# A weight tile's lo half in four POOL operations of 256 columns instead of one of 1024

## What was changed

The subtraction that makes a tile's lo half is issued in four operations, each over a quarter of the columns. Only the last one signals TensorE. The first tile of the stream, whose lo half was made in two operations of 512 columns already, is as it was.

```diff
                 e.wait_ge(raw_loaded[s], 16 * (t // SLOTS) + 16)
                 e.wait_ge(hi_ready[s], 16 * (t // SLOTS) + (16 if s else 0))
-                e.tensor_tensor(wlo[:, s, :], raw[:, s, :], whi[:, s, :].bitcast(F32),
-                                ALU.subtract).then_inc(lo_ready, 1)
+                for q in range(4):
+                    cut = slice(256 * q, 256 * q + 256)
+                    low = e.tensor_tensor(wlo[:, s, cut], raw[:, s, cut], whi[:, s, cut].bitcast(F32), ALU.subtract)
+                low.then_inc(lo_ready, 1)
                 if t + LOOK < TILES:
                     cast(t + LOOK)
```

## The computation

```python
def first_block(...):
    h = h + hgrn2_mixer(rmsnorm(h, hgrn_norm[l]), ...)          # q, f, i, g, o: 1024 x 1024 each
    h = h + sq_relu_mlp(rmsnorm(h, mlp_norm[l]), up, down)      # square(relu(x @ up)) @ down, 4096 wide
    k_nope, k_rope, v = shared_mla_kv(h, ...)
    h = h + mla_mixer(...)                                      # 16 heads
    h = h + sq_relu_mlp(...)
    return rmsnorm(h, final_norm)

def second_block(x, ...):
    proj = rmsnorm_2(x, norm_mix) @ w_in
    att = dsa_attention(...)          # 16 heads over selected keys
    y = ssd_scan(...)                 # state space, chunks of 128
    merged = sigmoid(g_att) * y_att + sigmoid(g_ssm) * y_ssm
    x = x + merged @ w_out
    x = x + (silu(gate) * val) @ w_ffn_down
    return rmsnorm_2(x, norm_final)
```

## Where the time went without the edit

| | before |
|---|---|
| median of 3 runs | 2534.12 us |
| time of the profiled execution | 2532.07 us |
| its span | 2530.2 us |
| PE busy | 2452.8 us (97%) |
| PEld busy | 1967.8 us (78%) |
| DVE busy | 1536.5 us (61%) |
| ACT busy | 689.0 us (27%) |
| POOL busy | 1135.1 us (45%) |
| mean granted TensorE clock, share of full | 0.994 |

### Profiler output for the unedited kernel

The page is one execution under the profiler, slowest core; times in us unless marked ns, Lnnn a source line. Parts: engine busy times, 40 slices in busy tenths (PEclk is TensorE's granted clock), DMA queues, the critical chain, the costliest instruction groups (busy, mean ns, idle before and its releaser), DMA issues.

```text
span 2530.2 us, 30245 instructions
## 1 busy us (share of the span) xinstructions
PE 2452.8 (97%) x11271; PEld 1967.8 (78%) x11271; DVE 1536.5 (61%) x2130; ACT 689.0 (27%) x1383; POOL 1135.1 (45%) x760
## 2 busy tenths in 40 slices
PE   8889999999989999999999999999999999999997
PEld 7778888888767778888888677777767777888886
DVE  6874665365655644654656794656655786777711
ACT  3113531021244431200212313333322542322201
POOL 4334455555532225555555344333333335555554
PEclk9999999999999999999999999999999999999999
DMA  6334456565642225556565465555555546655554
GB/s 208 117 117 149 151 190 198 187 197 190 200 142 81 91 88 196 191 191 199 184 216 183 134 211 183 175 167 175 166 179 179 189 135 204 194 190 198 187 196 166
DMA packets 147862, 436.28 MB, mean 172 GB/s; under 512 B 14560, under 2 KB 14736, under 8 KB 147728
## 3 DMA queue, kind: packets, MB, share of 16 engines
q1 hardware_dynamic: 64752, 200.29, 26.5%
q0 software_dynamic: 64176, 198.73, 22.2%
q10 hardware_dynamic: 18800, 35.47, 4.2%
HBM read 415.27 MB, written 16.80 MB: 171 GB/s over the span
## 4 chain that ended last, share of the span: by engine, by line
PE 41%; issue 29%; POOL 23%; DVE 5%; DVEq 1%; ACT 1%; DMA 0%; POOLq 0%; SPq 0%; ACTq 0%
POOL w_lo L431 19%; PE bank L488 11%; PE bank L491 11%; PE bank L490 11%; POOL w_hi L404 5%; PE bank L1205 1%; PE bank L1199 1%; DVE mla_probs L2565 1%; PE bank L737 1%; PE bank L1227 1%; DVEq L2089 1%; PE bank L817 1%; DVE hgrn_keys L2086 1%; PE bank L820 1%; PE bank L819 1%
## 5 line engine op out<-in xcount | busy, mean ns | idle before, releaser
L431 POOL TENSOR_TENSOR w_lo<-w_raw,w_hi 128x1024 fp32r<-128x1024 f32 x375 | 902.2, 2406 | 8.0
L404 POOL DMA_DIRECT2D w_hi<-stream x375 | 227.1, 606 | 1361.5 <-PE bank L488 1199.7
L488 PE MATMUL bank<-x_hi,w_hi 128*128 128x512 f32 x1464 | 586.6, 401 | 12.9 <-DVE x_lo L2005 5.3
L491 PE MATMUL bank<-x_hi,w_lo 128*128 128x512 f32 x1464 | 572.4, 391 | 0.0
L490 PE MATMUL bank<-x_lo,w_hi 128*128 128x512 f32 x1464 | 571.8, 391 | 0.0
L488 PEld LDWEIGHTS bank<-x_hi,w_hi 128*128 128x128 f32 x1464 | 276.0, 189 | 87.2 <-issue 18.1
L491 PEld LDWEIGHTS bank<-x_hi,w_lo 128*128 128x128 f32 x1464 | 275.8, 188 | 59.5
L490 PEld LDWEIGHTS bank<-x_lo,w_hi 128*128 128x128 f32 x1464 | 276.3, 189 | 56.3 <-issue 2.2
L2197 DVE TENSOR_TENSOR relu_sq<-relu 128x512 f32<-128x512 f32 x64 | 179.1, 2798 | 98.5 <-ACT relu L1530 98.5
L488 PE MATMUL bank<-hidden_hi,w_hi 128*128 128x512 f32 x512 | 199.2, 389 | 0.0
L490 PE MATMUL bank<-hidden_lo,w_hi 128*128 128x512 f32 x512 | 199.2, 389 | 0.0
(11 more groups left out here) (449 smaller groups left out, 4372.5 us busy)
## 6 DMA issues: line engine op xcount, KB each, us to landing
w_hi<-stream POOLq DMA_DIRECT2D x375, 512.0 KB, 4.7
w_raw<-stream SPq DMA_DIRECT2D x375, 512.0 KB, 3.7
projections<-spill_out ACTq DMA_DIRECT2D x56, 256.0 KB, 2.0
ssm_x<-projections ACTq DMA_DIRECT2D x4, 1024.0 KB, 8.0
gate_tiles<-projections ACTq DMA_DIRECT2D x16, 256.0 KB, 3.3
ssm_z<-projections ACTq DMA_DIRECT2D x16, 256.0 KB, 3.3
residual<-x_in SPq DMA_DIRECT2D x4, 512.0 KB, 6.6
toeplitz<-bias_by_distance POOLq DMA_DIRECT2D x4, 512.0 KB, 7.0
```

The costliest lines, as they stand in the source:

```text
L404: e.dma_start(in_slot(whi, t % SLOTS, o), in_stream(o)).then_inc(hi_ready[t % SLOTS], 16)
L431: e.tensor_tensor(wlo[:, s, :], raw[:, s, :], whi[:, s, :].bitcast(F32), ALU.subtract).then_inc(lo_ready, 1)
L488: mm = e.matmul(out, wh, rh, start=first, stop=False)
L491: return e.matmul(out, wl, rh, start=False, stop=last)
```

## Measured

The edit hardly moved the run time (+0.46%).

The changed kernel takes 2544.74 us (median of 7 runs, 2541.58 to 2549.76); the kernel before took 2533.04 us beside it (7 runs). The ratio is 1.0046, 95% interval 1.0035 to 1.0058: slower by 11.7 us. The span of the profiled execution went from 2530.2 to 2543.0 us.

A forecast was written before the change was run, and what follows sets the result against it. TensorE, busy 97% of the span, was taken as the limit in most of the kernel; shorter VectorE waits less some 1 us of new POOL waits were summed to 4.5 us gained, so 2529.6 us, range 2522 to 2538.

The forecast's parts named there:

- The step that failed: VectorE's SBUF operations that meet POOL's lo operation: let in at a shorter operation's end, waiting at most 0.8 us, not 2.4.
- The strongest case against the forecast: VectorE let in only after POOL's fourth operation: 0.74 us longer each, some 6 us lost, 2540 us; chance of slower 0.17.
- The waits for POOL: TensorE's new waits for POOL's lo halves, put at some 1 us and taken off the gain.
- a tile has 5.4 us and POOL needs 3.7: POOL's step per tile of 24 matmuls grows from 3.0 to 3.7 us, still 1.7 us under the tile's 5.4 us.
- Four operations were put at 3.15 us: POOL's lo half as four operations of 256 columns: 0.79 us each, 3.15 us together, against one of 2.41 us.
- POOL's load: POOL's total busy time grows by 0.28 ms, off the critical path.
- The forecast's own terms: Returns of 1.5 us at x_lo, 1.5 HGRN chain, 2 mla_probs, 1 elsewhere, less 1 for POOL waits; stated sum 4.5 us.
- the 1.5 us forecast at x_lo: TensorE's 5.3 us wait for VectorE's x_lo: 1.5 us of it returns.
- The gain forecast at mla_probs: TensorE's 5.2 us wait for VectorE's mla_probs: 2 us of it returns.
- the 1.5 us forecast for the HGRN chain: TensorE's waits for hgrn_queries (6.8 us) and behind level_keys, fed by hgrn_keys (7.1 us): 1.5 us returns.

## Looking back

### Why the prediction was wrong

Slower by 11.7 us (2544.74 against 2533.04 us) where 4.5 us faster was forecast. **The main cause is that four POOL operations finish the lo half later than one, and mostly do not let VectorE in between.** TensorE's waits for lo halves rose from 3.7 to 11.2 us, and its waits for VectorE's mla_probs from 5.2 to 8.0 us. These two make 10.3 of the 12.8 us between the spans of the two profiles. They came back with a signal on each of the four (10.9 and 8.0 us). Where only the first 16 tiles had four operations they were 3.7 and 5.2 us as before, and the kernel took 2528.64 us.

**The step that failed** was "if a shorter operation lets VectorE in at its end, such a wait falls from up to 2.4 to at most 0.8 us". The four follow with no gap (0.73 us each, with records that overlap a little, and 2.81 us together), and VectorE is mostly let in only after the fourth. The square of the MLP met the group and took 3.12 us on average instead of 2.80. An mla_probs of 128 columns that met it took 3.27 us instead of 2.87, and TensorE's wait behind such operations rose by the same 0.40 us by which the group is longer, mostly from 0.83 to 1.22 us. The strongest case against the forecast named this mechanism and priced it at 6 us over the kernel before, with each met operation 0.74 us longer. The 0.74 us was 0.40, and the sum was low all the same, because it had the waits for VectorE alone and not those for POOL.

That it is the close following rests on one run, and two more bound it. With a drain between the four, VectorE came in (1.24 us for the square). With a signal on each of the four it did not, and the kernel took 2548.41 us. With one whole operation and three one-column ones behind it, VectorE came in at the end of the whole one, so close following alone is not enough. What makes a following operation with 256 columns hold VectorE off, and one with a single column not, was not isolated.

The SBUF page of the Trainium skill ("SBUF — State Buffer", section "SBUF: two separate sides") says that VectorE and GpSimd share a port pair, that a VectorE operation with two SBUF inputs (as the square has) and a GpSimd operation that reads SBUF exclude each other there, that whichever starts first has the pair for the whole instruction, and that the other is blocked fully. The trace agrees on the block (a 0.69 us operation took 3.74 us). It does not agree that one instruction is the unit: VectorE was held through four. Nor does the recorded start tell who has the pair: that square had begun 0.37 us before POOL's first operation.

**The waits for POOL were priced at 1 us and cost 7.5.** That a tile has 5.4 us and POOL needs 3.7 was true of whole tiles in a steady stage and is why 359 of 375 tiles cost nothing. Three kinds of tile were missed:
- At the changes of stage VectorE has one SBUF operation after another. Where its sum or x_lo operation had begun 0.38 to 0.47 us ahead of POOL's first, the engines took turns, each POOL operation with VectorE beside it took 1.2 us, and the lo half took up to 4.65 us. Eight TensorE waits, 5.2 us, stand behind such groups. With one operation again on 33 tiles there, and four elsewhere, the waits were gone (one of the eight lay at the start and one just behind those tiles) and the kernel took 2540.3 us, 8.2 us over the kernel before instead of 11.7; the two ratios' intervals overlap (1.0021 to 1.0052 and 1.0035 to 1.0058).
- Where TensorE uses only a part of a tile, it takes the next after 3.9 us, and POOL sets the pace: two waits of 0.95 us each became 1.32 and 1.34 us.
- Where POOL itself began late with no wait that the profile names, an existing wait grew from 0.58 to 0.99 us.

**The lo operation was sized too long, and this did not help.** Four operations were put at 3.15 us, from 1326 ns for 512 columns with a fixed part of 0.25 us. They took 2.81 us: behind another operation the fixed part is 0.13 us, a third of the 0.40 us by which the group grew. POOL's load was never the point. With 1125 further one-column operations behind the signal the kernel took 2533.36 us (ratio 0.9995 to 1.0014). The forecast's own terms, 1.5, 1.5, 2 and 1 us less 1 us, add to 5.0 us and not to 4.5; next to a miss of 15 us this is nothing.

**A gain at the start is there, but not shown to be the one forecast.** With four operations on the first 16 tiles alone the kernel was 3.4 us faster (0.9981, interval 0.9969 to 0.9994); its mean clock was 0.9939 against 0.9933, an estimated 1.5 of the 3.4 us. TensorE's wait for the first x_lo fell from 5.3 to 2.1 us in the profile of the changed kernel, but the profile of that run, with the same operations there, has 2.9 us for x_lo and 3.6 us for x_squares, more than the 5.3. So the 1.5 us forecast at x_lo is not borne out. The gain forecast at mla_probs became a loss of 2.8 us. At hgrn_queries, part of the 1.5 us forecast for the HGRN chain, nothing moved (6.8 us): a lo operation met VectorE's chain ahead of it both before (2.72 us for one hgrn_keys) and after (turns of 0.71 to 0.94 us).

**The clock** does not explain the sum, though it moves whole stages in a pair of profiles. It was at half for 32 us of the profile before and 37 us of the one after, 2.2 us of the 12.8. These are windows of the kernel before (busy us by engine in the order PE, PEld, DVE, ACT, POOL; the third number from the end is the granted share of TensorE's clock):

```profile
0.00:130.00 130.00, 114.92 (x547) 95.85 (x548) 98.06 (x178) 33.91 (x66) 51.24 (x38) 0.95 0.53 166
...
700.00:780.00 80.00, 69.83 (x324) 52.58 (x323) 47.48 (x81) 37.26 (x83) 23.77 (x16) 1.00 0.37 119
```

And of the changed kernel:

```profile
0.00:130.00 130.00, 118.79 (x594) 98.85 (x595) 98.34 (x195) 36.78 (x72) 67.46 (x88) 1.00 0.54 174
...
700.00:780.00 80.00, 67.29 (x289) 49.93 (x288) 47.16 (x77) 33.36 (x75) 24.73 (x37) 0.94 0.36 114
```

The changed kernel had the full 2.4 GHz through the first 130 us, where the one before was for parts of the time at 1.2 GHz (0.95 of 130 us, 6.5 us of clock). That was this one execution: with four operations on the first 16 tiles alone the profile has 0.95 there again:

```profile
0.00:130.00 130.00, 116.15 (x552) 96.86 (x553) 92.84 (x180) 34.76 (x68) 62.03 (x83) 0.95 0.52 166
```

TensorE reached tile 16 (counted from 0) 8.9 us earlier than before in the profile of the changed kernel, but only 1.2 us earlier in this one, and 1.5 us earlier with a signal on each of the four. So nearly all of the 8.9 us belongs to that one execution and not to the change. The changed kernel lost 4.8 us of clock between 700 and 780 us, where the one before lost none. Over all runs the mean clock was 0.9933 before and 0.9927 after, an estimated 1.5 of the 11.7 us. In the kernel with two operations of 512 columns, which took 2538.56 us, it was 0.9921, about 3.0 of its 6.5 us. Whether the later lo halves bring such falls about was not settled: between 700 and 780 us the clock also fell (0.98) in the profile with four operations on the first 16 tiles alone, whose lo halves there are as before.

### What to carry to other kernels

Cutting an operation does not by itself let the other engine in: if the parts follow without a gap, they block it as one, for longer. Price a later result not only by the slack of a steady tile but at the short tiles and the changes of stage, where the two engines contend. If the cut helps in one place, make it there only: here four operations on the first 16 tiles gained 3.4 us, and on all tiles they lost 11.7. And before a gain is read from one pair of profiles, see whether a third has it: the 8.9 us at the start did not come back.

### What the runs showed of the hardware

- Four POOL operations of 256 columns in a row mostly shut VectorE out for all 2.81 us. In some places the two took turns: POOL's operations took 1.2 us instead of 0.73, and VectorE's of 512 columns 1.01 to 1.22 us instead of 0.69 to 0.75. For two kinds (sums of two SBUF tiles into the residual, and the x_lo operations) a lead of 0.38 to 0.47 us on the group went with turns and one of 0.25 to 0.37 us, but for one case, with shutting out; for mla_probs a lead of up to 0.52 us did not help (3.61 us). What decides was not isolated.
- With one operation of 1024 columns a start 0.47 us ahead did not help: 3.44 us.
- A POOL drain behind a load issued from POOL's queue held the engine for 3.5 us. It ended 4.8 us after the issue began, and the median landing of such loads is 4.7 us. That it waits for the load was not tested.
- In the windows from 720 to 740 us the profile of the changed kernel shows 0.84 of the clock and that of the kernel before 1.00, some 3 us of clock. From 700 to 725 us TensorE had waited 4.3 us in the changed kernel and 2.8 us in the one before; that this brought the clock down was not tested.
